# A hybrid decoder layer on one core: weight panels in four slots in turn, VectorE's long steps a quarter group later, and head 1's scores moved into the expert stage's first group

## The chip, the core and the metric

The kernel runs on one core of a Trainium2 chip, all in float32. Such a core has TensorE (PE, the matrix engine), VectorE (DVE), ScalarE (ACT) and GpSimd (Pool), each with an instruction queue of its own, SyncE (SP), which here only issues DMAs, and 16 DMA engines that all queues share. The engines work in step by semaphores alone. The metric is the device time of one execution in microseconds.

## The reference, cut to what matters

One decoder layer on 512 tokens of width 1024, with 256 memory tokens:

```python
hn = rms_norm(h, g_mix)
q, kc, vc, ks, vs, kw, vw, nsa_gate, u, v, merge = split(hn @ w_in)
o_nsa  = nsa_attention(...)       # 8 heads; compressed, selected and window branch
o_gmlp = chunked_gmlp(u, v, ...)  # 128x128 causal position mixing
mg = sigmoid(merge)               # two gates of width 1024
y = mg[0] * (o_nsa @ w_nsa_out) + mg[1] * (o_gmlp @ w_gmlp_out)
h = h + y @ w_mix_out
h = h + memory_cross_attention(rms_norm(h, g_xattn), rms_norm(mem, g_mem), w_xq, w_xkv, w_xo)
h = h + peer_ffn(rms_norm(h, g_peer), w_peer_q, sub_keys, peer_u, peer_v)
return rms_norm(h, g_final)
```

`peer_ffn` has 8 heads. For each token and head it projects a query, scores it against two sets of 128 keys, takes the top 16 of each half and of their 256 sums, and so picks 16 of 16384 experts. Of each it reads one row of `peer_u` (a dot product with the token, then gelu and the head's softmax weight) and one row of `peer_v`, which is added with that weight. With 512 tokens that is 65536 rows of 4 KB from each table, 537 MB in all.

## The kernel before

**Stages.** The tokens are four tiles of 128. Chunk 0 is tile 0 and chunk 1 is tiles 1 to 3. Stage one does the trunk (all but the experts) of tile 0. Stage two does tile 0's experts on VectorE, and beside them, on TensorE, ScalarE and VectorE, the trunk of chunk 1. Stage three, the expert stage, does the experts of tiles 1 to 3 in 96 groups of four rows of each table: VectorE does the dots, and TensorE adds up the `peer_v` rows by matmuls with diagonal weights.

**Stage two's order** is what the change is about. It is a loop over 64 groups `G` (`ALL0`), eight for each head of tile 0, and each takes two `peer_u` and two `peer_v` rows. Group 20, for example, is the fifth of the third head. On VectorE a group is: weighing (L1707), dot 0 (L1702), first quarter, row addition 0 (L1722), second quarter, dot 1, third quarter, row addition 1, in the fifth group of a head the top-16 of the next head (`topk0`), and the fourth quarter. A quarter holds the trunk's steps that `BESIDE[G][quarter]` lists. ScalarE runs the same table: the first and second quarter, then the gelu of the group's two dots (L1362, which waits for both), then the third and fourth. TensorE runs all the steps of a group one after the other and waits only for data, banks and panels. It also projects the next head of tile 0 in the second group of a head (L1080) and scores it in the fourth (L1088). `interleaved` fills the table: each step has a price, and they are laid out in even steps of the summed price over 62 groups, up to `t1`, the top-16 of head 0 for tile 1.

**Steps by name**, each a tuple with the chunk and a number: `hid` (hidden layer of the compression), `u`, `v` (gMLP inputs), `vn` (normalises the v rows: ScalarE's square root L1256, VectorE L1565 to L1570), `cmp`, `spatial`, `c` (compressed branch), `att` (one of 48 attention units; its scores, transposes and outputs are on TensorE at lags of 0, 2 and 4 steps), `ot` (transposes a tile's attention output), `mg` (half a merge gate: 8 matmuls and a sigmoid), `y` (one of 8 column blocks of y; in chunk 1, y 6 and y 7 also make their own merge gates), `mix`, `norm x1` (VectorE writes `xn`, TensorE transposes, or turns, it, and ScalarE and VectorE copy a half each), `xqa` and `xq` (queries of the memory attention; `xqa` takes the first two tiles), `xa` (its 12 units and 3 steps of lag), `xo` (its output projection, L812 as for mix), `norm p1`, `q1` and `s1` (queries and scores of an expert head for tiles 1 to 3, L1098 and L1110), `t1`.

**Slots.** Weights come in panels of 1 MB into six slots of SBUF, `W[0]` to `W[5]`. SP issues them in the order in which `panel_turns` lists them, and each first waits until the last product that used the slot's panel before is filled (`used`). A wait there holds up all that SP has behind it. In stage two slots 0, 1 and 2 are free, and slot 5 is from the end of attention on.

**Banks.** PSUM has eight banks. Stage two's results take six of them in turn, so a step on TensorE can begin only when the result of six results ago has been read.

**Scores for stage three.** Heads 0 and 1 (`EARLY_HEADS = 2`) are projected and scored for tiles 1 to 3 at the end of stage two, the others in the first groups of stage three. The panel of a head's keys and query weights, `pw` (1.18 MB), is loaded by SP once the scores of the head before are done. In stage three the top-16 of the next head comes in a head's first group, behind its weighing.

## Time and profile before

| | us |
|---|---|
| median of 3 runs | 2008.1 (2007.2 to 2009.34) |
| the profiled execution | 2008.92 |
| its span, first to last instruction | 2007.2 |
| TensorE busy in it | 1700.2 |
| VectorE busy | 1228.2 |
| ScalarE busy | 569.7 |
| Pool busy (issues the gathers) | 1033.8 |

Times in the trace are microseconds from the span's start. TensorE's float32 matmuls have two records each, so 8 matmuls of the code are 16 in the trace. An idle time in square brackets stands ahead of an instruction, with what ended it. "Issue" means that nothing in the profile shows what was waited for. The granted clock is a share of 2.4 GHz: 1.00, or 0.5 at the lower level of 1.2 GHz.

### The profile page before, as it was taken

The page shows a single profiled execution, that of the slowest core. Times are in us where ns is not written, and L with a number is a line of the kernel's source. Part 1 is how long each engine was busy: PE and PEld are TensorE (multiplying, and loading weights), DVE is VectorE, ACT ScalarE, POOL GpSimd, SP SyncE. Part 2 cuts the span into 40 slices and gives each one's busy share as a digit, 9 for nine tenths or more (in the row PEclk, how much of TensorE's full clock was granted, in tenths as well). Part 3 has the DMA queues.
Part 4 walks back from the last instruction along what each step waited for, and adds up shares of the span by engine and source line. Part 5 has one row for each costly group of instructions (what it writes and reads, how often), then busy time and mean ns, then how long its engine had stood idle before and what let it go on. Part 6 is the DMA issues. An engine that isn't in the chain of part 4 may idle for free.

```text
span 2007.2 us, 19090 instructions
## 1 busy us (share of the span) xinstructions
PE 1700.2 (85%) x6064; PEld 1034.5 (52%) x6064; DVE 1228.2 (61%) x3103; ACT 569.7 (28%) x1258; POOL 1033.8 (52%) x1072
## 2 busy tenths in 40 slices
PE   7999989989999988868669999878878777777786
PEld 7989867766565667637434444333333333332332
DVE  1123136578877747765866656677666766676664
ACT  2263211035565213231222222321321222222221
POOL 0000014435343334524577776577777777777773
PEclk9799999799797998979779999998898999999899
DMA  9435548968665868755799999999999999999996
GB/s 383 169 147 213 208 148 318 367 218 319 226 207 186 299 255 323 262 194 201 244 408 421 420 420 420 418 418 419 419 420 419 419 419 419 419 418 419 420 420 251
DMA packets 165843, 656.89 MB, mean 327 GB/s; under 512 B 18672, under 2 KB 18928, under 8 KB 152944
## 3 DMA queue, kind: packets, MB, share of 16 engines
q0 software_dynamic: 147456, 536.94, 68.4%
q1 hardware_dynamic: 17136, 109.31, 14.2%
q10 hardware_dynamic: 1152, 9.44, 1.2%
q8 instruction: 49, 0.80, 0.1%
q14 instruction: 50, 0.41, 0.1%
HBM read 653.51 MB, written 2.10 MB: 327 GB/s over the span
## 4 chain that ended last, share of the span: by engine, by line
DMA 18%; PE 12%; DVE 9%; POOL 9%; issue 4%; ACT 1%; DVEq 0%; POOLq 0%; SPq 0%; ACTq 0%
DMA V<-peer_v_dram,row_no 13%; PE bank L1148 9%; POOL U L709 4%; DMA U<-peer_u_dram,row_no 4%; POOL V L709 4%; DVE U L1702 4%; PE bank L1098 2%; DMA pw<-peer_w_dram 0%; ACT diag L1337 0%; DVE h L1722 0%; DVE hot L1671 0%; DVE hot L1673 0%; DVE sel L1675 0%; DVE h L1801 0%; ACT L1309 0%
## 5 line engine op out<-in xcount | busy, mean ns | idle before, releaser
L1148 PE MATMUL bank<-V,diag 128*128 128x512 f32 x1520 | 735.2, 641 | 178.8 <-DMA V<-peer_v_dram,row_no 177.0
L709 POOL DMA_INDIRECT U<-peer_u_dram,row_no x512 | 514.6, 1005 | 341.4 <-DVE dot L1702 218.3
L709 POOL DMA_INDIRECT V<-peer_v_dram,row_no x512 | 506.4, 989 | 316.1 <-DVE h L1722 175.2
L1148 PEld LDWEIGHTS bank<-V,diag 128*128 128x128 f32 x1520 | 303.8, 205 | 598.1 <-issue 356.6
L1702 DVE CUSTOM_DVE_ANT_0 U<-U,bank 128x1024 f32<-128x1024 f32 x384 | 445.6, 1216 | 134.8 <-DMA U<-peer_u_dram,row_no 134.8
L802 PE MATMUL bank<-hnT,W 128*128 128x128 f32 (+1 forms) x960 | 231.5, 402 | 6.2 <-DMA W<-w_panels_dram 5.3
L802 PEld LDWEIGHTS bank<-hnT,W 128*128 128x128 f32 x960 | 155.3, 204 | 72.7 <-issue 19.1
L1702 DVE CUSTOM_DVE_ANT_0 U<-U,hp 128x1024 f32<-128x1024 f32 x128 | 156.1, 1220 | 18.7 <-DMA U<-peer_u_dram,row_no 18.6
L1722 DVE SCALAR_TENSOR_TENSOR h<-V,wgt,h 128x1024 f32<-128x1024 f32 x128 | 164.0, 1281 | 0.4
L1384 ACT ACTIVATE gel<-dot 128x4 f32<-128x4 f32 x96 | 19.6, 205 | 499.6 <-DVE dot L1702 499.5
L714 POOL COPY row_no<-eidx 128x16 uint32<-128x16 uint32 x32 | 8.5, 265 | 270.7 <-DVE eidx L1678 270.6
L1337 ACT ACTIVATE diag<-ident,wgt 128x128 f32<-128x128 f32 x380 | 121.3, 389 | 79.4 <-PE bank L1148 66.4
L1098 PE MATMUL bank<-hnX,pw 128*128 128x384 f32 x256 | 92.3, 517 | 17.8 <-DMA pw<-peer_w_dram 15.5
L1707 DVE TENSOR_TENSOR wgt<-gel,gate 128x4 f32<-128x4 f32 (+1 forms) x160 | 26.2, 164 | 94.0 <-ACT gel L1384 84.8
L1098 PEld LDWEIGHTS bank<-hnX,pw 128*128 128x128 f32 x256 | 51.4, 203 | 58.4 <-DMA pw<-peer_w_dram 17.2
L1362 ACT ACTIVATE gel<-dot 128x2 f32<-128x2 f32 x64 | 13.0, 203 | 205.1 <-DVE dot L1702 204.8
L950 PEld LDWEIGHTS bank<-vsw,pt 128*128 128x128 f32 x320 | 46.9, 217 | 36.0 <-issue 34.6
L812 PE MATMUL bank<-W,yT 128*128 128x256 f32 x256 | 58.6, 391 | 6.0 <-DMA W<-w_panels_dram 5.2
L1524 DVE CUSTOM_DVE_ANT_0 sm<-bank,causal 128x128 f32<-128x128 f32 (+3 forms) x64 | 31.1, 487 | 48.2 <-PE bank L940 48.0
L950 PE MATMUL bank<-vsw,pt 128*128 128x64 f32 x320 | 55.3, 311 | 4.1 <-issue 3.9
L812 PEld LDWEIGHTS bank<-W,yT 128*128 128x128 f32 x256 | 50.1, 197 | 13.9 <-issue 5.8
L866 PE MATMUL bank<-blk,W 128*128 128x14 f32 (+1 forms) x256 | 48.0, 358 | 5.3 <-DMA W<-w_panels_dram 5.3
(211 smaller groups left out, 1949.3 us busy)
## 6 DMA issues: line engine op xcount, KB each, us to landing
W<-w_panels_dram SPq DMA_DIRECT2D x84, 1024.0 KB, 7.3
pw<-peer_w_dram SPq DMA_DIRECT2D x8, 1152.0 KB, 8.5
pw<-peer_w_dram ACTq DMA_DIRECT2D x8, 1152.0 KB, 9.0
U<-peer_u_dram,row_no POOLq DMA_INDIRECT x512, 7.6
V<-peer_v_dram,row_no POOLq DMA_INDIRECT x512, 7.5
h<-x_dram SPq DMA_DIRECT2D x7, 512.0 KB, 8.4
gain<-gains_dram SPq DMA_DIRECT2D x7, 512.0 KB, 10.3
out_dram<-hp SPq DMA_DIRECT2D x4, 512.0 KB, 6.3
```

Source lines behind the costliest of these rows:

```text
L709: pool.indirect_dma_start(dst, None, table, bass.IndirectOffsetOnAxis(ap=row_no[:, slot, e:e + 1], axis=0)).then_inc(signal, 16)
L802: mm = pe.matmul(dst, w(k), act(k), start=(k == 0), stop=(k == k_tiles - 1))
L812: mm = pe.matmul(dst[:, n * 256:(n + 1) * 256], act(k), w[:, k, :], start=(k == 0), stop=(k == KD - 1))
L866: mm = pe.matmul(cols_c, w[k // 8][:, k % 8, c * P:(c + 1) * P], blk[:, i, k, :, lo:hi], start=(k == 0), stop=(k == BLOCK // 2 - 1))
L950: mm = pe.matmul(dst[:, 0:DK], pt[ch][:, (u - u0) % 3, kb * P:(kb + 1) * P], vsw[:, kb, br - 1, g * DK:(g + 1) * DK], start=(kb == 0), sto ...
L1098: mm = pe.matmul(bank[:, PROJ1, 0:N1 * P], pw[:, k, p * P:(p + 1) * P], hnX[1][:, k, :], start=(k == 0), stop=(k == KD - 1))
L1148: mm = pe.matmul(bank[:, OUT1[i] + n, :], diag1[:, g % 2, j, :], V1[g % VG][:, j, n * 512:(n + 1) * 512], start=(k == 0 and j == 0), stop= ...
L1337: ins = act.activation(diag[:, slot, j, :], ident[:], ACT.Copy, scale=wgt[:, e0 + j:e0 + j + 1])
L1524: free(dve.tensor_tensor_reduce(out=sm[ch][:, i % 3, 0:w], in0=src[:, 0:w], in1=causal[:, (3 - t) * P:(3 - t) * P + w], scale=1.0, scalar= ...
L1702: ins = dve.tensor_tensor_reduce(out=u_rows[j], in0=u_rows[j], in1=act_rows, scale=1.0, scalar=0.0, op0=ALU.mult, op1=ALU.add, accum_out=d ...
L1707: dve.tensor_tensor(wgt[:, es], gel[:, es], gate[:, slot, es], ALU.mult).then_inc(signal, 1)
L1722: dve.scalar_tensor_tensor(out=h[:, 0, :], in0=V0[:, G % VG0, j, :], scalar=wgt[:, e:e + 1], in1=h[:, 0, :], op0=ALU.mult, op1=ALU.add).th ...
```

## The change

It does six things.

1. `EARLY_HEADS` is 1. Head 1's projection and scores (`project1`, `scores1`, and ScalarE's copies) are written ahead of the first group of stage three, and the heads after it keep their groups. On TensorE nothing else stands between the old place and the new. On ScalarE the copies go behind the gelu of group 63 and the copy of the first tile's input into PSUM, and ahead of the first gelu of stage three.
2. VectorE gets a table of its own, `BESIDE_DVE`: the steps in `LONG` go a quarter group later than the plan has them, and nothing overtakes them.
3. The merge gates of columns 6 and 7 of chunk 1 become `mg` steps with their price, ahead of y 0, with the last `ot` step behind the first of them. The summed price up to `t1` rises from 648.3 to 669.1, so each step ahead of y stands at a smaller share of the 62 groups, by up to one group.
4. `vn` of chunk 1 comes ahead of the four `u`, and `hid` 1 behind them.
5. The 16 last panels of chunk 1 go through slots 0, 1, 2 and 5 in a fixed turn, `xo` among them.
6. ScalarE waits for its own last exponential ahead of the gate of column 6, whose place in SBUF was attention's.

```diff
-EARLY_HEADS = 2
+EARLY_HEADS = 1
+LONG = ("kvc", "v", "vn", "vsw", "y", "mix", "xo", "t1")
@@ projections
-    out += gated + [("hid", ch, 0)] + u[:2] + [("hid", ch, 1)] + u[2:] + [("vn", ch), ("cmp", ch)]
+    out += gated + [("hid", ch, 0), ("vn", ch)] + u + [("hid", ch, 1), ("cmp", ch)]
@@ second_part
-    return out + [("ot", 1, NT - 1)] + [("y", 1, c) for c in range(KD)] + memory_part(1)
+    out += [("mg", 1, c, g) for c in range(EARLY_GATES, KD) for g in range(2)]
+    out.insert(out.index(("mg", 1, EARLY_GATES, 1)), ("ot", 1, NT - 1))
+    return out + [("y", 1, c) for c in range(KD)] + memory_part(1)
+def a_stretch_later(beside):
+    out, least = [[[] for _ in range(4)] for _ in range(ALL0)], 0
+    for at in range(4 * ALL0):
+        for it in beside[at // 4][at % 4]:
+            least = min(4 * ALL0 - 1, max(least, at + (it[0] in LONG)))
+            out[least // 4][least % 4].append(it)
+    return out
@@ panel_turns
-    turns += [(p, i % 3 if p[0] == "xo" else (0, 1, 2, 5)[i % 4]) for i, p in enumerate(second[n_own:])]
+    a, b, c = (n_own % 3, (n_own + 1) % 3, (n_own + 2) % 3)
+    turns += zip(second[n_own:], (a, b, 5, c) * 3 + (5, c, a, b))
@@ tensor, first group of stage three (hd = b + EARLY_HEADS + 1 behind it)
+                if g == 0:
+                    for p in range(2):
+                        project1(EARLY_HEADS, p)
+                    for part in range(2):
+                        scores1(EARLY_HEADS, part)
@@ scalar, mg
+                    if ch and i == EARLY_GATES and g == 0:
+                        act.wait_ge(probs_ready, len(UNITS))
@@ scalar, stage three
             copy_hp1(0)
+            for p in range(2):
+                copy_query1(EARLY_HEADS, p)
+            for part in range(2):
+                copy_scores1(EARLY_HEADS, part)
@@ vector, stage two (also for quarters 2 and 4)
-                        beside(BESIDE[G][2 * j])
+                        beside(BESIDE_DVE[G][2 * j])
```

Three places show how instructions move. On TensorE, groups 6 to 11, the compression's hidden layers (`blk`), the u products (`hnT,W`), a projection for tile 0 (`pw`), `cmp` (`hidT`) and the spatial products (`wsT`); before:

```order
L866 MATMUL bank<-blk_120,W1_80 128x48 x8
L802 MATMUL bank<-hnT_50,W2_81 128x384 x16
L866 MATMUL bank<-blk_120,W0_79 128x48 x8
L866 MATMUL bank<-blk_120,W1_80 128x48 x8
L866 MATMUL bank<-blk_120,W0_79 128x48 x8
L866 MATMUL bank<-blk_120,W1_80 128x48 x8
L1080 MATMUL bank<-hnX0_51,pw_141 128x128 x16
L802 MATMUL bank<-hnT_50,W2_81 128x384 x16
L876 MATMUL bank<-hidT_59,w2_sb_58 64x31 x4
L882 MATMUL bank<-w2_sb_58,hidT_59 31x64 x4
L892 MATMUL bank<-wsT_123,vn1_90 128x128 x4
L1088 MATMUL bank<-pw_141,pq0_142 128x128 x2
```

and now:

```order
L877 MATMUL bank<-blk_120,W1_80 128x48 x8
L813 MATMUL bank<-hnT_50,W2_81 128x384 x16
L813 MATMUL bank<-hnT_50,W0_79 128x384 x8
L1089 MATMUL bank<-hnX0_51,pw_141 128x128 x16
L813 MATMUL bank<-hnT_50,W0_79 128x384 x8
L877 MATMUL bank<-blk_120,W1_80 128x48 x8
L877 MATMUL bank<-blk_120,W2_81 128x48 x8
L877 MATMUL bank<-blk_120,W1_80 128x48 x8
L877 MATMUL bank<-blk_120,W2_81 128x48 x8
L887 MATMUL bank<-hidT_59,w2_sb_58 64x31 x4
L893 MATMUL bank<-w2_sb_58,hidT_59 31x64 x4
L903 MATMUL bank<-wsT_123,vn1_90 128x128 x12
```

All four u products stand between the two hidden layers, `cmp` directly behind the second, and the slots of the second layer's panels have changed from 0 and 1 to 1 and 2.

On SP, from the third mix panel to the last output panel (`W0` is slot 0; mix 2 and 3, two gains, four query panels, four output panels); before:

```order
L657 DMA W0_79<-w_panels_dram 128x2048
L657 DMA W1_80<-w_panels_dram 128x2048
L627 DMA gain2_134<-gains_dram 128x1024
L627 DMA gain3_135<-gains_dram 128x1024
L657 DMA W2_81<-w_panels_dram 128x2048
L657 DMA W5_84<-w_panels_dram 128x2048
L657 DMA W0_79<-w_panels_dram 128x2048
L657 DMA W1_80<-w_panels_dram 128x2048
L657 DMA W2_81<-w_panels_dram 128x2048
L657 DMA W0_79<-w_panels_dram 128x2048
L657 DMA W1_80<-w_panels_dram 128x2048
L657 DMA W2_81<-w_panels_dram 128x2048
```

and now:

```order
L668 DMA W5_84<-w_panels_dram 128x2048
L668 DMA W0_79<-w_panels_dram 128x2048
L638 DMA gain2_134<-gains_dram 128x1024
L638 DMA gain3_135<-gains_dram 128x1024
L668 DMA W1_80<-w_panels_dram 128x2048
L668 DMA W2_81<-w_panels_dram 128x2048
L668 DMA W5_84<-w_panels_dram 128x2048
L668 DMA W0_79<-w_panels_dram 128x2048
L668 DMA W5_84<-w_panels_dram 128x2048
L668 DMA W0_79<-w_panels_dram 128x2048
L668 DMA W1_80<-w_panels_dram 128x2048
L668 DMA W2_81<-w_panels_dram 128x2048
```

The last four, xo 0 to 3, went into slots 2, 0, 1 and 2, and now go into 5, 0, 1 and 2. Ahead of this piece mix 0 and 1 went into slots 2 and 5, whose panels before them were used up to y 7; now they go into 1 and 2, whose panels before them are used up to y 3.

On VectorE, group 44, behind the last mix addition and up to the top-16 of the next head (`hv`), with the first normalised tiles of x (`xn`) and the copies of their transposes (`hnX1`); before:

```order
L1702 ISA dot_76 128x1
L1431 RECIPROCAL sums_64<-sums_64 128x1
L1432 SCALAR_TENSOR_TENSOR xn_126<-h_49,sums_64,gain2_134 128x1024
L1446 COPY hnX1_52<-bank 128x4x128
L1722 SCALAR_TENSOR_TENSOR h_49<-V0_159,wgt_78,h_49 128x1024
L1702 ISA U0_0_157,dot_76<-U0_0_157,hp0_139 128x1024
L1702 ISA dot_76 128x1
L1431 RECIPROCAL sums_64<-sums_64 128x1
L1432 SCALAR_TENSOR_TENSOR xn_126<-h_49,sums_64,gain2_134 128x1024
L1446 COPY hnX1_52<-bank 128x4x128
L1722 SCALAR_TENSOR_TENSOR h_49<-V0_159,wgt_78,h_49 128x1024
L1635 MAX hv_147<-bank 128x8 x2
```

and now, from the last mix addition on:

```order
L1744 SCALAR_TENSOR_TENSOR h_49<-V0_159,wgt_78,h_49 128x1024
L1625 TENSOR_TENSOR h_49<-bank,h_49 128x512
L1724 ISA U0_0_157,dot_76<-U0_0_157,hp0_139 128x1024
L1724 ISA dot_76 128x1
L1744 SCALAR_TENSOR_TENSOR h_49<-V0_159,wgt_78,h_49 128x1024
L1657 MAX hv_147<-bank 128x8 x2
L1661 MAX_INDEX hi_148<-hv_147,bank 128x8
```

The two normalisations and copies are gone from ahead of the top-16. The first of them stands right behind it, in the fourth quarter, and the second in group 45. At the end of the stage `t1` moves in the same way from the fourth quarter of group 60 to the first of group 61.

## Rows read from the trace of the kernel before

**Rows 1.** The page's first line.
```profile
span 2007.2 us, 19090 instructions
```

**Rows 2.** Stretches: busy us of each engine, granted clock, DMA share, GB/s.
```profile
485.00:668.00 183.00, 171.19 (x734) 109.38 (x734) 141.66 (x423) 114.34 (x218) 72.96 (x67) 0.84 0.68 230
668.00:785.00 117.00, 111.15 (x429) 79.67 (x430) 69.14 (x132) 20.55 (x33) 45.59 (x38) 0.97 0.75 274
785.00:902.00 117.00, 84.40 (x321) 56.66 (x319) 84.78 (x205) 40.32 (x81) 46.89 (x42) 0.85 0.71 254
902.00:985.00 83.00, 64.59 (x261) 51.09 (x262) 52.13 (x100) 18.91 (x35) 35.68 (x31) 0.87 0.65 226
...
1010.00:1950.00 940.00, 766.57 (x1702) 334.79 (x1703) 635.55 (x1664) 227.07 (x595) 699.08 (x759) 0.93 1.03 419
```

**Rows 3.** TensorE in order of time, compression: start, us, instruction, [idle before].
```profile
412.42 1.13 PE L892 MATMUL bank<-wsT,vn 128*128 128x128 f32 x8 [3.31 <-issue]
...
413.83 3.63 PE L892 MATMUL bank<-wsT,vn 128*128 128x128 f32 x16
...
444.68 1.52 PE L908 MATMUL bank<-kcT,qT 64*128 64x31 f32 x16 [2.03 <-DVE sm L1491]
447.07 2.88 PE L915 MATMUL bank<-vc,pt 31*128 31x64 f32 x16 [0.88 <-ACT pt L1210]
```

**Rows 4.** The same view, end of attention to the first mix.
```profile
667.30 0.66 PE L1009 MATMUL bank<-ident,otok 128*128 128x128 f32 x4 [1.34 <-DVE otok L1539]
668.65 2.85 PE L802 MATMUL bank<-qT,W 128*128 128x384 f32 x8 [0.69 <-ACT qT L1274]
...
700.16 10.48 PE L802 MATMUL bank<-hnT,W 128*128 128x384 f32 x32
...
736.49 23.44 PE L812 MATMUL bank<-W,yT 128*128 128x256 f32 x96 [5.21 <-DMA W<-w_panels_dram]
```

**Rows 5.** The same view, the turns of x and the first queries.
```profile
790.47 1.97 PE L795 MATMUL bank<-ident,xn 128*128 128x128 f32 x8 [4.93 <-DVE xn L1432]
795.44 9.16 PE L850 MATMUL bank<-hnX,W 128*128 128x256 f32 x32 [3.00 <-issue]
...
809.10 5.46 PE L850 MATMUL bank<-hnX,W 128*128 128x128 f32 x32 [3.62 <-ACT hnX L1192]
```

**Rows 6.** The same view, the output projection.
```profile
902.00 24.44 PE L812 MATMUL bank<-W,xoT 128*128 128x256 f32 x112 [0.65 <-DVE xoT L1624]
930.41 20.32 PE L812 MATMUL bank<-W,xoT 128*128 128x256 f32 x80 [3.96 <-DMA W<-w_panels_dram]
```

**Rows 7.** VectorE in order of time, its step vn.
```profile
410.63 0.18 DVE L1565 RECIPROCAL vsum<-vsum 128x3 f32<-128x3 f32 x1 [16.75 <-ACT vsum L1256]
```

**Rows 8.** VectorE: a dot, the top-16's first row, y 4's first row, what follows.
```profile
691.18 1.22 DVE L1702 CUSTOM_DVE_ANT_0 U<-U,hp 128x1024 f32<-128x1024 f32 x1
...
693.52 0.49 DVE L1635 MAX8 hv<-bank 128x8 f32<-128x128 f32 x2
...
701.76 0.55 DVE L1588 TENSOR_TENSOR yT<-bank,sg 128x384 f32<-128x384 f32 x1
...
703.35 0.15 DVE L1707 TENSOR_TENSOR wgt<-gel,gate 128x2 f32<-128x2 f32 x1
```

**Rows 9.** VectorE: the start of t1, the last rows of tile 0, a first weighing.
```profile
978.70 0.49 DVE L1635 MAX8 hv<-scs 128x8 f32<-128x128 f32 x2 [8.04 <-ACT scs L1330]
...
1005.00 2.60 DVE L1722 SCALAR_TENSOR_TENSOR h<-V,wgt,h 128x1024 f32<-128x1024 f32 x2
...
1017.98 0.16 DVE L1707 TENSOR_TENSOR wgt<-gel,gate 128x4 f32<-128x4 f32 x1 [0.27 <-ACT gel L1384]
```

**Rows 10.** Score matmuls of two attention steps, and the stretch between them.
```profile
605.34 2.04 PE L940 MATMUL bank<-ksT,qT 64*128 64x512 f32 x2 [3.70 <-DVE nmax L1524]
...
632.20 1.12 PE L940 MATMUL bank<-kwT,qT 64*128 64x512 f32 x2
...
605.30:632.20 26.90, 26.86 (x76) 16.46 (x77) 16.15 (x43) 14.07 (x25) 9.01 (x10) 0.56 0.53 173
```

More of the change, by code:

```diff
@@ L129, in memory_part @@
     return out + [it for i in range(n) for it in (("xo", ch, 1, i), p[i])] + p[n:]
-def gates_early(ch, c):
-    return ch == 0 or c < EARLY_GATES
 def results(it):
@@ L158, in results @@
     if k == "y":
-        return [(r, ch, i) for r in (("a", "b") if gates_early(ch, i) else ("m0", "m1", "a", "b"))]
+        return [("a", ch, i), ("b", ch, i)]
     if k == "xop":
@@ L191, in panels_of @@
     if k == "y":
-        out = [("nsa_out", ch, i // 4), ("gmlp_out", ch, i // 4)]
-        return out if gates_early(ch, i) else out + [("merge", ch, i)]
+        return [("nsa_out", ch, i // 4), ("gmlp_out", ch, i // 4)]
     if k in ("mix", "xo"):
@@ L518, in hybrid_block @@
         BESIDE = interleaved()
+        BESIDE_DVE = a_stretch_later(BESIDE)
         def panel(name, k, n):
@@ L1276, in item @@
                     free(act.activation(xkT[:, i, :], need(act, it)[:, 0:MEM], ACT.Copy), it)
-                elif key == "mg" or key == "y" and not gates_early(ch, i):
-                    for g in (it[3:] or range(2)):
-                        src = need(act, (f"m{g}", ch, i))
-                        free(act.activation(gate_of(ch, i, g), src[:, 0:w], ACT.Sigmoid), (f"m{g}", ch, i))
+                elif key == "mg":
+                    g = it[3]
+                    src = need(act, (f"m{g}", ch, i))
+                    if ch and i == EARLY_GATES and g == 0:
+                        act.wait_ge(probs_ready, len(UNITS))
+                    free(act.activation(gate_of(ch, i, g), src[:, 0:w], ACT.Sigmoid), (f"m{g}", ch, i))
                 elif key == "xq":
@@ L1409, in _ @@
                     soft(PICKS0 + b + 1)
-                hd = b + EARLY_HEADS
+                hd = b + EARLY_HEADS + 1
                 if hd < PH:
@@ L1749, in _ @@
                         if j == 0:
-                            beside(BESIDE[G][1])
+                            beside(BESIDE_DVE[G][1])
                 if G >= ALL0:
@@ L1758, in _ @@
                     gate0(hd + 1)
-                beside(BESIDE[G][3])
+                beside(BESIDE_DVE[G][3])
             def weigh1(g):
```

30 lines of the change are left out of this document (14 added, 16 removed).

## The prediction

> **What bounds the kernel now.** I read the stages first [rows 1, 2]. From 1010 us the DMA engines are full (share 1.03, 419 GB/s) up to 1950 us: this expert stage is bound by bytes, the change takes none away, and its end moves one for one with its start. That start is set before 1010 us, where VectorE works through 64 groups of tile 0's experts while TensorE does the trunk of tiles 1 to 3 beside it. From 485 to 985 us TensorE is busy 94, 95, 72 and 78% of the stretches [rows 2], VectorE 77, 59, 72 and 63%. So TensorE is nearly the bound, and the chain is TensorE's work plus its gaps. The lines of TensorE with an idle time in brackets are those gaps: the normalised v rows (3.31), the compression (2.03, 0.88) [rows 3], the last transposed output (1.34, 0.69), the first mix panel (5.21) [rows 4], the turns of x (4.93, 3.00, 3.62) [rows 5], the last output panel (3.96) [rows 6]. The clock is part of a gap's price: 96 mix matmuls behind the 5.21 took 23.44 us, 0.244 each [rows 4], and 80 behind the 3.96 took 20.32, 0.254 each, where 112 ahead of it took 24.44, 0.218 each [rows 6]: 2.5 and 2.9 us on top.
>
> **Part 1, vn ahead of u: 3.5 us.** VectorE stood 16.75 us at its vn step for ScalarE's square root, which is queued behind the u activations [rows 7]; TensorE then waited 3.31 us [rows 3]. Now the root stands ahead of all four u, and the rows are ready while TensorE still does u. In exchange cmp follows hid 1 directly, with no u between: I estimate 1.2 us, about one activation pair (no row shows it; between 0 and 2.5). The 16 matmuls behind the gap took 3.63 us where 8 took 1.13 [rows 3]: 1.4 more come back. 3.31 - 1.2 + 1.4 = 3.5, from 2 to 4.7.
>
> **Part 2, order of the groups: 2.9 us, less 2.** A group's VectorE work is two dots and two row additions, 2.34 us for one of each (691.18 to 693.52) [rows 8], about 4.8 in all with the weighing; a top-16 every eighth group takes 8.2 (693.52 to 701.76) [rows 8], and what stands in the fourth quarter comes after it. The plan now has mg 6 and 7 priced as steps of their own, so all earlier steps move about half a group ahead. In group 12 step c 1 comes ahead of the top-16, and the 2.03 and 0.88 us behind it go. In group 20, attention step 10 now stands behind the top-16, with no mg to cover it: TensorE can be two steps ahead of VectorE, so it stands about 7.4 us instead of 2.5. But VectorE limits that cluster: counted through to step 14 it ends within 0.3 us of before (26.5 us after step 8 against 26.8). Group 28 is alike. I take 0 for the two, and 2 us lost for the half group (0.5 x 4.8 = 2.4) that VectorE does more between attention step 0 and y 0; the ends are -7 and +2.
>
> **Part 3, mg 6 and 7 ahead of y: 2.0 us.** The last ot step now has mg matmuls on both sides, some 5 us each (10.48 for a pair) [rows 4]. They hide the 1.34 and 0.69. The sigmoids on ScalarE wait for nothing new: their wait on the last exponential is on ScalarE's own, earlier work.
>
> **Part 4, the panels before mix: 1.1 us only.** The first mix panels sat behind the last y in slots 2 and 5, and landed 5.2 us late. Now they go into slots 1 and 2, free after y 3. But TensorE's mix also waits for VectorE's last y. TensorE takes 5.2 us per y; VectorE 1.6 (701.76 to 703.35) [rows 8], with groups between and a top-16 in group 36. I count from TensorE's first y: before, mix began at 736.49 - 668.65 = 67.8, less 20.6 for the two mg pairs inside, 47.2. After: VectorE ends y 0 at 6.6, y 1 at 12.1, the rest of group 36 with its top-16 at 22.7, y 2 at 24.3, y 3 at 28.4 (weighing, a dot and a row between), y 4 at 32.6, y 5 at 37.8, y 6 at 41.9, y 7 at 45.8. TensorE has filled y 7 at 42. So the wait for a panel becomes a wait of 4 us for VectorE: mix begins at 46.1, a gain of 1.1, and the half clock behind the gap stays. Behind y 3 the queue of SP has three x tiles and two panels, 3.5 MB, for 18 us: 194 GB/s more in a stretch that moves 274 of 419 [rows 2], so it should just do. Ends: 4 us lost if they land late, 7.7 gained (5.2 + 2.5) if VectorE is on time.
>
> **Part 5, the turns of x: 3.8 us lost.** Group 44 has a top-16. Before, norm steps 2 and 3 stood ahead of it; now the last mix addition stands in its second quarter and norm 2 behind the top-16. With mix beginning at zero, TensorE ends the last mix at 48. VectorE then adds (0.7), dot and row (2.4), top-16 (8.2), normalises (1.5): tile 2's xn is there at 60.9, where TensorE had it at 54.0 (790.47 - 736.49) [rows 4, 5]. TensorE's gap of 4.93 becomes about 12. The query part follows at 65, not 58.95. But the next wait there, 3.62 us for ScalarE's copy, was itself the old top-16 (ScalarE's gelu of group 45 waits for its dots), and it shrinks to about 1: the whole queries begin at 76.4 against 72.6 (809.10 - 736.49). Loss 3.8; ends 0 and 8, the latter if all of the query part runs at half clock.
>
> **Part 6, output panels in four slots: 6.9 us.** xo 3 no longer reuses the slot of xo 0. All four lie in slots free once the queries are done, some 25 us early. 3.96 + 2.9 [rows 6]. Little can take its place: VectorE waits for TensorE at these steps and not the reverse. In group 52 step xa 11 moves behind the top-16; the chain from there is 3.9 us longer but starts earlier by about as much: 0, ends -3 and +3.
>
> **Part 7, handover: 0.4 us.** VectorE stood 8.04 us for head 0's scores ahead of t1 [rows 9]. One group quarter more (weigh and dot, 1.4 us) now fits into it, and what is left behind t1, up to the last row additions at 1005.00 to 1007.60 [rows 9], is 1.4 shorter, and with it the way to Pool's first gathers of the expert stage. Head 1's two projections stood in the same place on TensorE; only ScalarE's copies move behind its last gelu. The second projection then starts some 7 us later, the scores are copied near 1011, ahead of the first weighing (1017.98 before, 1016.6 now) [rows 9] and head 1's top-16: no wait. But the next pw load (1.18 MB, 2.8 us at 419 GB/s) falls from a stretch with room into the full one: -1. Ends -3 and +1.4.
>
> **The sum.** 3.5 + 2.9 - 2 + 2.0 + 1.1 - 3.8 + 6.9 + 0.4 = 11.0. The profiled execution has a span of 2007.2 and took 2008.9; the median is 2008.1. So a span of 1996.2, and 1997.1 us on the median.
>
> **The clock, two ways.** Behind the 3.70 us gap at 605 a pair of score matmuls took 2.04 us, and at 632 the same took 1.12 [rows 10]; the granted clock between was 0.56 of 2.4 GHz, so mostly at the 1.2 GHz level, though TensorE was busy 26.86 of 26.90 us [rows 10]. The Trainium skill (TensorE: Matmul & The Clock Gate, Part 1: The HAM clock gate) has it that idling takes the clock to half and that activity soon gives the whole clock back. By that rule the longer gaps of parts 2 and 5 would each cost a microsecond or two more; by the row, up to 12. The sum has neither.
>
> **Rivals.**
> - A, VectorE on time at the last y (its groups are quicker there than I count, as it idles ahead of y 0): the 4.1 and the 2.5 come back, 1997 - 6.6 = 1990.5. Against it: the count of part 4 has little give. 12%.
> - B, VectorE becomes the bound of attention and query stages: parts 2 and 5 cost their lower ends (-7 for -2, -8 for -3.8), 1997.1 + 9.2 = 2006. For it: VectorE is busy 77% from 485 to 668 [rows 2] and does more there. 17%.
> - C, the clock, slower: the gap of 7.4 us in group 20 is followed by a half-clock stretch like that at 605, 27 us. With 2.04 for 1.12, TensorE loses 27 x (1 - 1.12 / 2.04) = 12 us, and another 8 behind the 12 us gap of part 5: 1997.1 + 20 = 2017. It decides if TensorE, not VectorE, limits the attention of tile 2; from one such stretch with part 5's lower end (12 + 4.2) it is slower than 2012.1. Against it: half-clock stretches are in the attention before too. 14%.
> - D, the panels do not come early: x tiles and panels queue behind the gathers, mix starts 5 us later than before: 1997.1 + 6 = 2003. 7%.
> - The forecast, 1992 to 2002: 50%.
>
> **Range and chances.** 1988 to 2012. A measurement here can tell 0.2%, 4 us, from no change: faster is below 2004.1, slower above 2012.1. Faster: the forecast, A, most of D and a part of B, 0.68; same: the rest of B and D and the mild half of C, 0.19; slower 0.13.
>
> **What would show it.** Right: no TensorE wait for W at the first mix or in xo, but one for a y step of about 4 us; a gap of about 12 ahead of the second turn of x; VectorE's wait at vn down from 16.75 to under 10; Pool's expert gathers starting about 11 us earlier; the same 985 us behind them. Wrong: a wait for W that stays, the full stage starting early yet taking longer, or half-clock stretches in attention that add up to more than before.

## The result, and the profile after

| | before | changed | forecast |
|---|---|---|---|
| median, us | 2008.4 (2007.2 to 2009.3) | 1982.9 (1980.4 to 1984.3) | 1997.1 (1988 to 2012) |
| profiled execution: span, us | 2007.2 | 1981.9 | 1996.2 |

The changed kernel is faster by 25.5 us, or 1.2%: ratio 0.988, 95% interval 0.9864 to 0.9896. The direction was forecast, and the size was not: 11 us were forecast, and the time lies 5 us below the range.

The page's first line, answering to [rows 1]:

```profile
span 1981.9 us, 19098 instructions
```

I cut both traces at the same events on TensorE and compared the stretches of time between them. The moved merge products 6 and 7 take about 20.6 us in either kernel and are left out of the stretch that holds them (before the one from y 0 to the mix, now the one ahead of y 0).

| stretch, us | before | changed | gained | forecast |
|---|---|---|---|---|
| start to first spatial matmul | 412.4 | 407.4 | 5.0 | with the next |
| to the first attention score of tiles 1 to 3 | 70.2 | 67.4 | 2.8 | 6.4 (parts 1, 2) |
| to y 0 | 186.0 | 182.5 | 3.5 | 0 (parts 2, 3) |
| to the first mix | 47.2 | 46.1 | 1.1 | 1.1 (part 4) |
| to the first score over the memory (turns of x) | 78.7 | 79.7 | -1.0 | -3.8 (part 5) |
| to the output projection | 86.8 | 81.4 | 5.4 | 0 (part 6, group 52) |
| to head 0's query product | 60.8 | 53.4 | 7.3 | 6.9 (part 6) |
| to the end, by way of the first mixing product | 1044.4 | 1043.4 | 1.1 | 0.4 (part 7) |

TensorE of the changed kernel in order of time: start, us, instruction, count, [idle before]. They answer to [rows 3 to 6].

```profile
405.83 0.65 PE L887 MATMUL bank<-hidT,w_sb 128*64 128x31 f32 x8 [0.64 <-ACT hidT L1279]
...
407.39 4.45 PE L903 MATMUL bank<-wsT,vn 128*128 128x128 f32 x24
...
437.00 1.55 PE L919 MATMUL bank<-kcT,qT 64*128 64x31 f32 x16
438.48 1.99 PE L926 MATMUL bank<-vc,pt 31*128 31x64 f32 x16
...
442.68 3.75 PE L813 MATMUL bank<-W,hnT 128*128 128x256 f32 x8 [1.18 <-ACT kwT L1258]
...
515.43 1.19 PE L951 MATMUL bank<-kwT,qT 64*128 64x256 f32 x2 [6.45 <-DVE nmax L1546]
...
611.39 1.09 PE L1020 MATMUL bank<-ident,otok 128*128 128x128 f32 x4 [5.11 <-DVE nmax L1546]
...
661.58 0.60 PE L1020 MATMUL bank<-ident,otok 128*128 128x128 f32 x4
662.01 10.49 PE L813 MATMUL bank<-hnT,W 128*128 128x384 f32 x32
...
724.05 4.33 PE L823 MATMUL bank<-W,yT 128*128 128x256 f32 x11 [4.67 <-DVE yT L1615]
...
784.30 1.97 PE L806 MATMUL bank<-ident,xn 128*128 128x128 f32 x8 [11.96 <-DVE xn L1454]
788.16 9.47 PE L861 MATMUL bank<-hnX,W 128*128 128x256 f32 x32 [1.89 <-issue]
...
799.33 3.81 PE L861 MATMUL bank<-hnX,W 128*128 128x128 f32 x32 [0.83 <-ACT hnX L1207]
...
868.14 4.42 PE L813 MATMUL bank<-xpT,xv 128*128 128x384 f32 x8 [4.15 <-issue]
...
875.21 0.69 PE L1071 MATMUL bank<-ident,xpn 128*128 128x128 f32 x2 [2.44 <-DVE xpn L1640]
877.82 0.69 PE L1071 MATMUL bank<-ident,xpn 128*128 128x128 f32 x2 [1.91 <-DVE xpn L1640]
...
885.13 41.71 PE L823 MATMUL bank<-W,xoT 128*128 128x256 f32 x192 [0.65 <-DVE xoT L1646]
```

Nearly every forecast sign is there. The gaps of 3.31, 2.03, 0.88, 1.34 and 0.69 us are gone. The gap behind the top-16 of group 20 is 6.45 us, where 7.4 was forecast. The first mix waits 4.67 us for VectorE's y and no longer for W. The second turn of x waits 11.96 us. The last output panel's wait is gone: 192 matmuls in one run of 41.71 us. What was not forecast is the row at 875.21. Before, TensorE stood 1.38 us ahead of its product with xv and then 10.11 us here; now the three gaps from 868.14 on are 4.15, 2.44 and 1.91.

```profile
883.98 0.60 PE L1062 MATMUL bank<-ident,xpn 128*128 128x128 f32 x4
894.68 0.69 PE L1062 MATMUL bank<-ident,xpn 128*128 128x128 f32 x2 [10.11 <-DVE xpn L1618]
```

VectorE of the changed kernel, answering to [rows 7] and [rows 9]: the wait at vn fell from 16.75 to 5.58 us, and that for head 0's scores is as long as it was.

```profile
372.34 0.18 DVE L1587 RECIPROCAL vsum<-vsum 128x3 f32<-128x3 f32 x1 [5.58 <-ACT vsum L1271]
...
954.72 0.49 DVE L1657 MAX8 hv<-scs 128x8 f32<-128x128 f32 x2 [7.87 <-ACT scs L1348]
```

Stretches of the changed kernel (busy us of PE, PEld, DVE, ACT, POOL; granted clock, DMA share, GB/s), answering to [rows 2]: attention, y, turns of x, queries, output, handover, and the stage bound by bytes, as full as before.

```profile
474.82:677.94 203.12, 186.58 (x809) 118.75 (x809) 152.87 (x441) 125.34 (x231) 80.59 (x75) 0.87 0.71 237
677.94:724.05 46.11, 41.45 (x129) 24.13 (x127) 39.41 (x89) 5.75 (x11) 20.88 (x17) 1.00 0.73 276
724.05:803.76 79.71, 64.41 (x316) 56.34 (x317) 53.75 (x103) 17.74 (x31) 35.54 (x30) 0.87 0.84 313
803.76:885.13 81.37, 66.14 (x236) 40.85 (x236) 54.75 (x138) 33.19 (x66) 28.98 (x28) 0.92 0.75 262
885.13:938.55 53.42, 45.64 (x216) 39.80 (x217) 38.15 (x58) 14.29 (x23) 28.48 (x23) 0.95 0.65 212
938.55:1004.05 65.50, 38.10 (x105) 21.62 (x106) 51.93 (x124) 10.24 (x25) 39.43 (x38) 0.76 0.81 295
1010.00:1925.00 915.00, 754.54 (x1675) 327.91 (x1673) 615.57 (x1608) 222.69 (x584) 680.46 (x740) 0.93 1.03 420
```

Pool's first gather of the expert stage, before and after:

```profile
998.79 1.72 POOL L709 DMA_INDIRECT U<-peer_u_dram,row_no  x1 [0.27 <-POOL row_no L714]
```

```profile
973.74 1.72 POOL L720 DMA_INDIRECT U<-peer_u_dram,row_no  x1 [0.27 <-POOL row_no L725]
```

It starts 25.1 us earlier, and 1008 us follow it in both kernels. So the whole difference arises ahead of it, as the forecast had it.

### The profile page after: what moved, and what is told of

It is laid out like the page before. It is cut to its first block, busy times and chain, and to the rows that moved or that the text cites. A ratio compares the mean times of both kernels' runs of the same rounds, so it can differ in the third digit from the quotient of the medians.

```text
span 1981.9 us, 19098 instructions
## 1 busy us (share of the span) xinstructions
PE 1686.6 (85%) x6064; PEld 1024.0 (52%) x6064; DVE 1226.7 (62%) x3103; ACT 575.9 (29%) x1263; POOL 1034.1 (52%) x1072
## 3 DMA queue, kind: packets, MB, share of 16 engines
q0 software_dynamic: 147456, 536.94, 69.6%
## 4 chain that ended last, share of the span: by engine, by line
DMA 17%; PE 13%; DVE 12%; POOL 6%; issue 3%; ACT 2%; DVEq 0%; POOLq 0%; SPq 0%; ACTq 0%
DMA V<-peer_v_dram,row_no 9%; PE bank L1157 9%; DMA U<-peer_u_dram,row_no 6%; DVE U L1724 6%; PE bank L1107 4%; POOL V L720 3%; POOL U L720 3%; DMA pw<-peer_w_dram 1%; ACT diag L1355 1%; DVE hot L1693 0%; DVE hot L1695 0%; DVE sel L1697 0%; ACT L1327 0%; PE bank L1119 0%; DVE hi L1669 0%
```

## Experiments

Sixteen kernels, four to a chip, each beside the kernel before. First each part was undone within the changed kernel, then done alone on the kernel before. Medians of one kernel differ by up to 4 us from chip to chip, and on one chip single runs of the kernel before took 1994.8 to 2009.9 us. So I also compare stretches; a difference "in the stretches" is of two profiled executions. These have a spread of their own: between kernels that are the same in a stretch, the way to the first spatial matmul differs by up to 5.6 us, attention by 4.8, and the compression, the turns of x, the queries and the way to the first mixing product by up to 1.6.

| run | median, us | ratio to before, 95% interval |
|---|---|---|
| e1 order of groups undone | 1982.8 | 0.9887 (0.9867 to 0.9906) |
| e2 output panel 3 undone | 1989.1 | 0.9914 (0.9895 to 0.9932) |
| e3 vn undone | 1988.6 | 0.9918 (0.9901 to 0.9935) |
| e4 shift undone | 1989.8 | 0.9916 (0.9899 to 0.9933) |
| e5 second head undone | 1979.2 | 0.9889 (0.9864 to 0.9913) |
| e6 e1 with merges among y, mix panels late | 1986.5 | 0.9928 (0.9905 to 0.9951) |
| e7 mix panels late | 1980.9 | 0.9901 (0.9876 to 0.9925) |
| e8 before, with the shift | 2001.9 | 0.9987 (0.9969 to 1.0005) |
| e9 the changed kernel again | 1979.0 | 0.9863 (0.9843 to 0.9883) |
| e10 shift of xo and t1 only | 1987.4 | 0.9906 (0.9888 to 0.9924) |
| e11 old order, then new | 1981.1 | 0.9872 (0.9849 to 0.9894) |
| e12 e11, second head undone | 1982.4 | 0.9876 (0.9855 to 0.9897) |
| e13 before, with vn | 1997.8 | 0.9952 (0.9934 to 0.9970) |
| e14 before, with output slots | 1999.6 | 0.9967 (0.9953 to 0.9981) |
| e15 before, with merges ahead | 2006.9 | 0.9995 (0.9983 to 1.0008) |
| e16 e11, last norm step in its old place | 1981.9 | 0.9879 (0.9861 to 0.9898) |

**The order of the groups.**

```diff
+    def price(it):
+        return 0 if it[0] == "mg" and it[2] >= EARLY_GATES else cost[it[0]]
-        done += cost[it[0]]
+        done += price(it)
```

> The changed kernel with all its parts, but the plan prices merge products 6 and 7 of tiles 1 to 3 at nothing, so every step stands in the group and quarter where it stood in the kernel before (long VectorE steps still a quarter later). Theory N (the order of the groups costs, as I forecast: 2.9 gained in the compression, 2 lost in attention, 3.8 in the turns of x): undoing it gives back 2.9, so 1980. Theory O (the two traces stage by stage: with the new order the 2.03 and 0.88 us gaps of the compression are gone, attention from 482.67 to 668.65 and the query part from 815.20 to 902.00 are together some 7 us shorter, the turns of x 2 to 3 longer): undoing it costs 6 to 8 us, so 1989 to 1991, with TensorE's wait of about 10 us back at the output of the third attention over the memory's last step (group 52) and the 12 us gap at the second turn of x back near 5.

1982.8: both theories fail, since the order is worth nothing as a whole. In the stretches each was half right. With the old order the turns of x are 3.2 us shorter (forecast 3.8); the mix begins 2.1 later behind y 0, and the queries take 3.9 longer. Attention is 2.4 and the compression 1.7 shorter, which the spread can account for: without the merges, attention takes 180.2 to 181.4 us in the four profiles with this order and the rest of the change (e1, e11, e12, e16), and 177.8 to 182.7 in the eight with the new one. The compression takes 65.4 to 67.0 with vn early and the old order, and 67.0 to 67.6 with the new. The wait behind group 52's top-16 is back (TensorE, in order of time):

```profile
868.07 0.60 PE L1075 MATMUL bank<-ident,xpn 128*128 128x128 f32 x4
878.78 0.69 PE L1075 MATMUL bank<-ident,xpn 128*128 128x128 f32 x2 [10.11 <-DVE xpn L1644]
```

In the old order the top-16 stands behind the score step after which TensorE has nothing left, and all of it is a gap. In the new order step xa 10 stands behind it too, so TensorE still has a product with xv to run under it.

**Output panels.** Undone in the changed kernel, then alone on the kernel before:

```diff
-    turns += zip(second[n_own:], (a, b, 5, c) * 3 + (5, c, a, b))
+    turns += zip(second[n_own:], (a, b, 5, c) * 3 + (a, b, c, a))
```

> The changed kernel, but output panel 3 takes the slot of output panel 0 again, as in the kernel before. Theory local price: TensorE's wait of about 4 us for W is back behind 112 output matmuls, and with the half clock behind it the whole costs 6.9 us: 1990. Rival, hidden: VectorE's groups around it set the handover, the kernel loses under 2 us: 1983 to 1985.

```diff
-    turns += [(p, i % 3 if p[0] == "xo" else (0, 1, 2, 5)[i % 4]) for i, p in enumerate(second[n_own:])]
+    turns += [(p, (5, 0, 1, 2)[p[2]] if p[0] == "xo" else (0, 1, 2, 5)[i % 4]) for i, p in enumerate(second[n_own:])]
```

> The kernel before with four slots for the output panels alone (panel 0 in slot 5, then 0, 1, 2). Theory local price: no wait for W in the output projection, no half clock behind it, 6 to 7 us less there and as much at the end: 2001 to 2002. Rival, VectorE sets the handover: the first query product comes 6 us earlier, the first mixing product only 2 to 3: 2005.

TensorE of the first, then of the second:

```profile
884.41 24.44 PE L823 MATMUL bank<-W,xoT 128*128 128x256 f32 x112 [0.65 <-DVE xoT L1646]
913.10 19.10 PE L823 MATMUL bank<-W,xoT 128*128 128x256 f32 x80 [4.25 <-DMA W<-w_panels_dram]
```

```profile
902.54 41.71 PE L812 MATMUL bank<-W,xoT 128*128 128x256 f32 x192 [0.65 <-DVE xoT L1624]
```

From the first of these products to the last it is 47.8 us against 41.7 in the changed kernel, and on the kernel before 48.7 against 41.7; the stretch to the query product is 6.1 longer and 7.0 shorter, the medians 6.3 and 7.3. The local price of 6.9 stands, and it stands alone.

**The rows vn.** Undone in the changed kernel (the diff reversed), then alone on the kernel before:

```diff
-    out += gated + [("hid", ch, 0)] + u[:2] + [("hid", ch, 1)] + u[2:] + [("vn", ch), ("cmp", ch)]
+    out += gated + [("hid", ch, 0), ("vn", ch)] + u + [("hid", ch, 1), ("cmp", ch)]
```

> The changed kernel, but the normalised v rows are made behind u again, with hid 1 among u, as before. Theory local price: compression starts 5.0 us later (the 3.31 us gap, 16 of 24 spatial matmuls at half clock, and about 0.9 of small differences), nothing after it makes up for it: 1988. My forecast's price was 3.5: 1986.4. Rival, absorbed: attention of tiles 1 to 3 waits for VectorE's top-16s in groups 20 and 28, which do not move with TensorE, so a later start of attention shortens those waits (6.45 and 5.11 us): 1983 to 1985.

> The kernel before with the new order of u, hid 1 and vn alone. Undone in the changed kernel (e3) the part cost 7.6 us up to the first attention score in the profiles, 5.7 on the medians against the changed kernel; my forecast's price was 3.5. Theory own worth: first spatial matmul near 407.5, not 412.4, attention begins 7 to 8 us earlier, 2000 to 2003. Theory absorbed: attention begins earlier, but VectorE's groups don't, and the gap behind group 20's top-16 grows: 2005 to 2007.

Undone, attention starts 7.7 us later (5.9 before the spatial matmuls, 1.8 behind). Alone, it starts 9.3 earlier (6.0 and 3.2), and the median falls by 9.0 on that chip. TensorE of the run on the kernel before, in the old order of groups:

```profile
437.20 1.99 PE L915 MATMUL bank<-vc,pt 31*128 31x64 f32 x16
439.12 0.62 PE L925 MATMUL bank<-ident,sm 128*31 128x128 f32 x4
440.68 1.06 PE L925 MATMUL bank<-ident,sm 128*31 128x128 f32 x4 [0.93 <-ACT sg L1280]
```

The gaps of 2.03 and 0.88 us in [rows 3] are gone here with no change of the order. They are gone in e3 too, where vn is late but the order is new:

```profile
443.50 1.55 PE L919 MATMUL bank<-kcT,qT 64*128 64x31 f32 x16
444.98 1.99 PE L926 MATMUL bank<-vc,pt 31*128 31x64 f32 x16
```

With the old order and a late vn they are there in every profile (before, e14, e15, and 1.28 and 0.87 in e8). So they need both VectorE's 16.75 us at vn and the top-16 of group 12 ahead of step c 1; either part of the change closes them, and they can be booked only once. In e3 attention took 4.6 us less than in the changed kernel, which looks like an absorbed delay. But e5 and e7, where vn is early, have the same shorter attention, and the section on the clock shows where it comes from.

The 5 to 6 us up to the first spatial matmul do not come from the spread. Some profiles get through the start of the program 4 to 5 us quicker than others, at a higher granted clock. Among the quick ones that matmul comes at 408.3 us with vn late (e15) and at 402.7 and 402.9 with vn early (e6, e7); among the others at 412.4 to 413.3 against 405.7 to 408.3.

**The shift of VectorE's long steps.** Undone, alone on the kernel before, and by halves:

```diff
-        BESIDE_DVE = a_stretch_later(BESIDE)
+        BESIDE_DVE = BESIDE
```

> The changed kernel, but VectorE takes its long steps in the quarter of TensorE's plan, without the quarter's delay. Theory shift costs at mix: VectorE adds its last y a quarter earlier, the 4.67 us wait at the first mix shrinks by the weigh, dot and row of a quarter, 2 to 4 us, the last mix addition also, nothing else moves on the path: 1979 to 1981. Theory shift helps: VectorE stands at y, mix and output steps for TensorE and does its expert rows late, its groups fall behind by 5 us or more by group 60, and the time is 1986 to 1990.

> The kernel before with one part of the change alone: VectorE takes its long steps a quarter of a group later. Run e4 gave 7.0 us as the price of this part within the changed kernel. Theory own worth: it brings 6 to 7 here too, 1999.5 to 2001, mostly between the last output product and the first mixing product, 76.1 us before. Theory needs the rest: in the kernel before VectorE stands for TensorE at these steps in any case (46.9 us in 11 waits at the mix and output additions) and TensorE's gaps for W set the time; it brings 0 to 3, 2003.5 to 2006.5.

```diff
-LONG = ("kvc", "v", "vn", "vsw", "y", "mix", "xo", "t1")
+LONG = ("xo", "t1")
```

> The changed kernel, but only the output additions and the first top-16 of tiles 1 to 3 come a quarter later; v, vn, vsw, y and mix steps don't. By the stages of run e4 (no shift at all) against the changed kernel, the shift of y and mix gave 2.6 us ahead of the first mix and 1.5 in the turns of x, that of xo and t1 1.2 behind the output and 4.3 at the handover. Theory both count: this kernel is slower than e9 by 3 to 4 us. Rival, the handover alone counts (what is lost earlier is made up, as VectorE's groups set the end): within 1 us of e9.

Without the shift the time is 1989.8, so the second theory of e4 holds. In the stretches, 2.6 us are lost ahead of the first mix, 1.5 in the turns of x, 1.2 on the way to the query product and 4.3 from there to the first mixing product, and 0.9 are won behind it, 8.7 in all. The 1.5 and about 1 of the 4.3 lie within the spread. TensorE at the first mix and VectorE at t1, without the shift:

```profile
725.66 3.78 PE L823 MATMUL bank<-W,yT 128*128 128x256 f32 x8 [7.27 <-DVE yT L1615]
```

```profile
948.27 1.27 DVE L1744 SCALAR_TENSOR_TENSOR h<-V,wgt,h 128x1024 f32<-128x1024 f32 x1
959.85 0.49 DVE L1657 MAX8 hv<-scs 128x8 f32<-128x128 f32 x2 [10.30 <-ACT scs L1348]
```

The wait for y is 2.6 us longer and that for the scores 2.4. As I read it, VectorE takes its steps in order: one that comes a quarter too soon stands for TensorE, and the dots and rows behind it stand too. Later they push the next step that TensorE waits for. With xo and t1 shifted alone (e10), the first losses are there (2.5 and 1.6 in the stretches), the last are not; the median lost 8.4 against e9, on the same chip, more than the stretches explain.

On the kernel before, the shift alone brought 3.3 us on the median, and the interval of its ratio includes no change at all (0.9969 to 1.0005). In the stretches it is 2.8 in the turns of x, 1.5 on the way to the query product and 1.1 behind it. The way from y 0 to the first mix was 2.3 longer in this profile, but not by the shift: the wait for the panel is 5.17 us, as before, and y began at a granted clock of 0.83 (666.22 to 676.00 us), where the kernel before had 1.00.

**The merges ahead of y, and the first mix panels.**

```diff
+    out.append(("ot", 1, NT - 1))
+    for c in range(KD):
+        out += [("mg", 1, c, g) for g in range(2) if c >= EARLY_GATES] + [("y", 1, c)]
+    return out + memory_part(1)
```

Beside this order, e6 has e1's prices and the old slots of the two mix panels.

> The kernel of run e1 (all parts, plan as in the kernel before, 1982.8 us), but merge products 6 and 7 stand among the y steps again, with the last transposed output directly ahead of y 0, and the first two mix panels in slots 2 and 5 again; the output panels keep four slots of their own. Theory local price: 2.0 for the two gaps at the last transposed output, and a first mix wait no longer than before as the wait for a panel and for VectorE lie side by side: 1984.5 to 1986. Theory VectorE at the last y: with the merges among y VectorE has time to be done with y 7, the mix begins on the landing of the panel; so a price of 5.2 plus half clock shows: 1988 to 1991.

```diff
-    turns += zip(second[n_own:], (a, b, 5, c) * 3 + (5, c, a, b))
+    turns += zip(second[n_own:], (a, b, 5, c) + (5, c, a, b) + (a, b, 5, c) + (5, c, a, b))
```

> The changed kernel, but the first two mix panels take the slots of the last two y panels, so they can only be loaded behind y 7, as before. Theory side by side: the wait of 4.67 us for VectorE's last y is replaced by one of about 5.2 to 6 for the panel: 1983 to 1985. Rival, one after the other: the panels land later than before since their load stands behind gathers, a gap of 8 us or more: 1987 or more.

The kernel of e15 is the changed one with every other part undone, which leaves the merges ahead of y:

```diff
+    out += [("mg", 1, c, g) for c in range(EARLY_GATES, KD) for g in range(2)]
+    out.insert(out.index(("mg", 1, EARLY_GATES, 1)), ("ot", 1, NT - 1))
```

> The kernel before with merge products 6 and 7 moved ahead of y alone, the last transposed output among them; plan, shift, vn, panels (mix late, output panel 3 in the slot of panel 0) and the second head as before. Theory forecast: the two gaps of 1.34 and 0.69 us go, 2.0: 2006. Theory VectorE late at the last y: without the merges between them TensorE's y steps run ahead, VectorE ends y 7 behind TensorE's last y, the panels that wait for y 7 land later still: mix is no earlier or 2 us later: 2008 to 2010.

The first mix on TensorE, in e7 and in e15:

```profile
718.66 3.75 PE L823 MATMUL bank<-W,yT 128*128 128x256 f32 x8 [8.69 <-DMA W<-w_panels_dram]
```

```profile
731.67 3.75 PE L827 MATMUL bank<-W,yT 128*128 128x256 f32 x8 [7.78 <-DMA W<-w_panels_dram]
```

The mix came 4.0 us later in e7 (50.1 behind y 0, not 46.1). The two waits do lie side by side, since both begin when TensorE has filled y 7, at 709.97 us. SP issues the panels at once, and VectorE ends its last y before they land:

```profile
710.00 1.87 SPq L668 DMA_DIRECT2D W<-w_panels_dram  x4
```

```profile
713.29 0.56 DVE L1615 TENSOR_TENSOR yT<-yT,sg 128x384 f32<-128x384 f32 x1
```

What was new is how long the panel takes: 8.7 us from issue to the mix, against 5.2 in the kernel before. In that time the gathers move about half of the bytes (queue q0, which carries 536.94 MB in the whole span). In the kernel before they move nothing in the same wait. DMA queues in e7 from 710.00 to 718.66 us, then before, from 731.31 to 736.49 (packets, MB, share of the 16 engines):

```profile
q1 hardware_dynamic: 221, 1.68, 54.0%
q0 software_dynamic: 433, 1.56, 46.9%
```

```profile
q1 hardware_dynamic: 200, 1.51, 83.0%
```

The same is seen in e15 (7.8 us beside 1.45 MB of gathers), and in e6 and e14, with the merges among y, the panel takes 5.3 and 5.2 us without gathers. The whole time of e7 can't be told from that of the changed kernel (1980.9, ratio 0.9901; the intervals overlap), so neither of its theories is borne out by the time.

In e15 attention is 3.0 us shorter (2.0 of it the two gaps), and the way from y 0 to the mix 2.4 longer, by the slower panel: nothing is left. So, as far as these runs show, the merges ahead of y bring something only with the early panels. In e6 the two gaps of [rows 4] are back, 1.34 and 0.69; its median is 3.8 over e1, which ran on another chip.

**The second head.**

```diff
-EARLY_HEADS = 1
+EARLY_HEADS = 2
```

The head's projections and scores in group 0 of the expert stage are taken out with it.

> The changed kernel, but the second head's projections and scores stand beside tile 0's experts again, as before. Theory free (my forecast's price 0.4, with the projection's 8 to 10 us wait for ScalarE's copy harmless): 1983 to 1984. Rival, costs more: VectorE's or ScalarE's last groups of tile 0 stand longer behind the added copies and t1, first mixing products 2 us or more later: 1985 or more. Rival, the other side: the pw load falls into the stretch with room and the head's scores are out of the way: 1981 or less.

From the first query product to the first mixing product it is 2.2 us shorter, and behind that 3.3 longer (981.1 against 977.9): the load moved is paid for in the stage bound by bytes. The ratio is that of the changed kernel within the interval.

**The clock.**

> The changed kernel itself, beside the three others on the same chip. It had 1982.9 us on another chip; between two profiled kernels that are alike up to the first mix (the changed one and run e7) attention of tiles 1 to 3 took 4.7 us less where the records show 38 us at half clock in it, against 51. If the clock's half stretches come by chance, this profile shows either, with the same instructions, and the median is 1980 to 1984. If they follow from the program, attention takes 203.1 us again (20.6 us of merges counted in) with 51 us at half clock.

The profiled execution took 1984.4 us, with every stretch within 1.2 us of the first profile; the other three runs, at a mean granted clock of 0.920 to 0.923, not 0.917, took 1978.1 to 1979.2. One program has runs some 5 us apart. Where such a difference comes from is seen between the changed kernel and e7, whose steps on TensorE are the same up to the mix: the same 13.7 us, 62 us into attention, in either.

```profile
536.70:550.40 13.70, 13.60 (x41) 8.80 (x42) 8.96 (x28) 8.73 (x20) 2.88 (x4) 0.51 0.56 158
```

```profile
532.30:546.00 13.70, 13.25 (x62) 8.19 (x63) 11.61 (x34) 10.92 (x23) 6.56 (x7) 1.00 0.68 210
```

At the 1.2 GHz level TensorE did 41 matmuls, at the 2.4 GHz level 62, and attention took 4.7 us longer. TensorE was busy for 13.60 and 13.25 of the 13.70 us, and in both it had stood 1.03 us just before. The profiles of e3 and e5 have no such stretch there either, that of e9 has it. This is behind e3's apparent 4.6 us. The start differs too: up to the first spatial matmul, at 407.39 and 402.91 us, e7 is 4.5 us quicker, and in the first 200 us it did 1237 matmuls at a granted clock of 0.95 where the changed kernel did 1220 at 0.93.

**Versions meant to be faster.** The old order up to the query part, the new one behind it:

`place(True)` is the old order (merges 6 and 7 priced at nothing), `place(False)` the new; cut:

```diff
+    turn = seq.index(("xqa", 1, 1)) + 1
+    for it, at in zip(seq, place(True)[:turn] + place(False)[turn:]):
```

> The changed kernel with the order of run e1 (as before) up to the first query products of tiles 1 to 3, and the changed order behind them. The stages of e1 and of the changed kernel: e1 is 3.2 us shorter from the first mix to the queries, the changed one 3.9 shorter from there to the output products. Theory stages add: it is 3 to 4 us faster than e9, 1979. Rival, VectorE's groups fix where the query part can end (the top-16 of group 52 comes after so many groups): what is gained ahead is waited for there, within 1 us of e9.

> As e11, but with the second head's scores beside tile 0's experts again (run e5, where the way from the first query product to the first mixing product was 2.2 us shorter and the rest 3.3 longer, and the median 1979.2 on another chip). Theory no difference, as the expert stage is bound by bytes: within 1.5 us of e11. Rival, moving the head costs: 2 to 4 us faster than e11, and the fastest of all.

```diff
-    turn = seq.index(("xqa", 1, 1)) + 1
+    turn = seq.index(("norm", "x1", 4)) + 1
```

> As e11 (order of before up to the query part, the changed order behind it), but the last norm step of x of tiles 1 to 3 also keeps its old place, group 45, where e11 had it in group 46. Theory my placing (e11's gap of 5.7 us ahead of the full queries was this late step): the gap falls to 3 or less, the query part begins at about 799.6, the output projection at 881, and the median is 2 to 4 us under e11's 1981.1. Theory groups (the top-16 of group 52 fixes the end): the query part begins earlier, the output projection does not: within 1.5 us of e11.

None beats the changed kernel. In e11 TensorE waits 5.71 us ahead of the full queries for the late norm step. With it in time (e16) the queries begin 3.1 us earlier than in the changed kernel, and nothing comes of it:

```profile
800.62 2.83 PE L1060 MATMUL bank<-xkT,xqT 128*128 128x256 f32 x12 [1.79 <-issue]
806.72 0.44 PE L1074 MATMUL bank<-ident,xpn 128*128 128x128 f32 x2 [3.27 <-DVE xpn L1643]
...
868.10 4.99 PE L816 MATMUL bank<-xpT,xv 128*128 128x384 f32 x8 [4.15 <-issue]
...
884.31 0.91 PE L826 MATMUL bank<-W,xoT 128*128 128x256 f32 x3 [0.65 <-DVE xoT L1649]
```

TensorE waits for VectorE's first memory softmax, and from there both kernels run alike: 868.10 and 868.14, 884.31 and 885.13. The output projection of e1, e9, e11, e12 and e16 begins between 883.3 and 884.9, wherever their queries begin (799.6 to 803.8). As I read it, VectorE's place in its own groups sets it; no run took that apart further. It is no fixed time: in e5 and e7, which are 5 to 6 us ahead at the mix, the projection begins at 879.5 and 880.2.

## Why the prediction missed, step by step

- **What bounds the kernel:** right that the stage bound by bytes moves as a block. Wrong that the chain ahead of it "is TensorE's work plus its gaps". That left VectorE's own standing without a price, and the shift of its long steps got no term: part 4 counted with the shifted order, but nobody's gain was booked. Undone, it costs 8.7 us in the stretches and 7.0 on the median; alone it brings 5.4 in the stretches and 3.3 on the median, which is not clear of the noise. Of the missing 14 us, 2.8 in the turns of x are the shift alone (e8), where I booked -3.8 and -1.0 was measured.
- **Part 1, vn, 3.5:** mis-sized. Measured 7.7 undone and 9.3 alone, up to the start of attention. The mechanism was right (the wait at vn fell from 16.75 to 5.58), but the 1.2 us for cmp behind hid 1 was too much (a wait of 0.64), and VectorE's freed time also closes the 2.03 and 0.88 without the new order (e13).
- **Part 2, order, 2.9 - 2:** the mechanism of the 2.9 is right (e3), but vn closes the same two gaps by itself (e13), so beside part 1 the order adds nothing here. The gaps of groups 20 and 28 are 6.45 and 5.11, where 7.4 was forecast, and the 2 lost in attention can't be told from the spread (e1). Attention was 3.5 shorter than before: 2.0 are part 3's gaps. The rest is not shown; the granted clock of attention without the merges rose from 0.84 (482.67 to 668.65 us) to 0.86 (474.82 to 657.30).
- **Part 3, merges, 2.0:** right in place and size (1.34 and 0.69 gone, back in e6), wrong that it stands alone: e15 gave nothing.
- **Part 4, mix panels, 1.1:** right to the tenth for the whole, with 4.67 us of wait for 4 forecast. Late panels would now cost 4.0 (e7), not because they wait longer to start but because they load beside gathers, which the count left out.
- **Part 5, turns of x, -3.8:** the gap of 12 came as counted (11.96), and the order costs 3.2 (e1). The shift paid most of it back.
- **Part 6, 6.9 and 0:** the panels right (6.1 to 7.0). The 0 for group 52 was the worst term: 5.4 was measured, 3.9 of it the order (e1). I counted a chain 3.9 us longer; it is in fact the product with xv that now runs under the top-16, and 1.38 and 10.11 us of gap became 4.15, 2.44 and 1.91.
- **Part 7, 0.4:** near, 1.1 measured: 0.8 on the way to Pool's first gather, where I took 1.4, and no loss behind it, where I took 1. Head 1 itself is worth 1 or nothing (e5).

The sum, in terms of stretches: 11.0 + 1.4 (compression) + 3.5 (attention) + 2.8 (turns of x) + 5.4 (queries) + 0.4 (output) + 0.7 (handover) = 25.2. Of the rivals none happened. A asked for VectorE on time at the last y, and it was not. D asked for a wait for W at the mix, and there was none. B and C were on the wrong side: by e16 VectorE seems to bound the queries, but of a time already shorter; and half-clock stretches did follow the gaps of groups 20 and 28 (0.50 from 514.80 to 525.00 and from 611.39 to 618.00 us), but attention had more of them before (0.84 against 0.86). The range failed because I gave the shift no bounds at all, and because a term of 0 had ends of only 3.

What stays open: e10's median lost more than its stretches; and how much of attention's 3.5 us is the clock's chance. Four profiles with the old attention (before, e8, e13, e14) lie between 184.1 and 186.0 us, all at 0.84; those with the new one lie at 182.0 to 182.7 or at 177.8 to 177.9, and no run shows whether the old one has the quicker case too. The parts that ran alone bring 9.0 + 7.3 + 3.3 + 0 on the medians, 6 short of the 25.5; with intervals of 2.5 to 3.6 us on each that is not clear of the noise, and the order, the early mix panels and the second head never ran alone.

## What to carry to other kernels

Where two engines hand steps to each other while each has work of its own, price a step's place on both. A step that an engine takes too soon makes it stand, and all its own work behind comes late at the next meeting. Look at what the waiting engine still has queued when a long operation of the other begins: a top-16 ahead of which one more product is ready costs that much less. And a transfer that starts later meets other traffic: the panel that took 5.2 us where no gathers ran took 8.7 beside them.

## What the runs showed of the hardware

The same instructions ran at either of TensorE's two clock levels, with TensorE busy for 13.60 and 13.25 of 13.70 us: 41 matmuls at a granted clock of 0.51, 62 at 1.00. A difference of 4.7 us out of 1980 comes with it, more than one part of this change. The Trainium skill (TensorE: Matmul & The Clock Gate, Part 1: The HAM clock gate) calls the number of slow matmuls at a kernel's start run-variable. The runs here agree with that, and show the same in the middle of a kernel. Where the Trainium skill (the same section) has activity give the full clock back, the stretch busy for 13.60 of 13.70 us at half clock speaks against it in this kernel, as [rows 10] did.
